# Gated linear unit ahead of the sample states, the sample states in two halves and two row groups

### What is the reference?

```python
# HGRN2: for each sequence and head, S is a 128x128 state, carried over the tokens
S = exp(blast)[..., None] * S + einsum('bshk,bshv->bhkv', kc * exp(blast - bcum), vc)
o = o * rsqrt(mean(o * o, axis=-1) + RMS_EPS)
o_hg = o * hg_norm_g * silu(gate)
# S5: y is the state space output
z = gelu(y)
o_ssm = z * sigmoid(z @ w_glu + b_glu)           # the gated linear unit
mix = concat([o_hg, o_ssm]) @ w_out              # the output projection
x = layer_norm(DN_ALPHA * x + mix)
# then PEER: queries, top 16 of product keys, and a mix of 16384 experts
```

### What does the change do?

TensorE runs the four `glu` jobs right after the last prompt state. The sample states come as pairs 0 and 1 (states 0 to 3) behind `glu`, and pairs 2 and 3 behind the first tile's `mix`. Within a pair, one state uses partitions 0 to 47 of `k_end` and `v_mask` and the other partitions 64 to 111, for which ScalarE writes the key ends of the last tile twice. ScalarE reads `o` and the key ends before it masks values, and spreads the nine masked copies over the stretch; the root of the mean squares comes after the four sigmoids. VectorE adds the states in two halves, behind the `oT` products and behind the first layer norm. GpSimd scales `s_samp` before it works on `x_tok`.

```diff
--- before.py
+++ after.py
@@ -88,7 +88,7 @@
         x_t = at("x_t", 8192, [P, DC, NT])
         z_t = at("z_t", 8192, [P, 4, SC, NCH])
         c_pow = at("c_pow", 10656, [P, 2, NPAIR, 5, 2, 16])
-        v_mask = at("v_mask", 10656, [48, 9, DHG])
+        v_mask = at("v_mask", 10656, [P, 9, DHG])
         q_peer = at("q_peer", 10656, [P, 2 * PH, NP])
         rows_v = at("rows_v", 15776, [P, DHG])
         wglu = at("wglu", 15776, [P, 4, DHG])
@@ -217,10 +217,11 @@
             JOBS += BETWEEN[h]
         JOBS += [("o", 0)] + [("kend", t) for t in range(3)]
         JOBS += [("S", 0), ("o", 1), ("S", 1), ("o", 2), ("S", 2)]
-        JOBS += [("Sb", b) for b in range(NB)]
-        JOBS += [("glu", m) for m in range(4)] + [("oT", t) for t in range(3)]
+        JOBS += [("glu", m) for m in range(4)] + [("Sb", b) for b in range(4)] + [("oT", t) for t in range(3)]
         for t in range(3):
             JOBS += [("mix", t, i) for i in range(2)]
+            if t == 0:
+                JOBS += [("Sb", b) for b in range(4, NB)]
             if t >= 1:
                 JOBS += [("x1T", t - 1, i) for i in range(2)]
         JOBS += [("x1T", 2, i) for i in range(2)]
@@ -689,19 +690,26 @@
                 if t == 0:
                     k_ends()
                 if t == 2:
-                    pe.wait_ge(vm_ready, 9)
+                    pe.wait_ge(vm_ready, 1)
                 evacuated(pe, "kend", t)
                 b = begin("S", t)
                 for hd in range(HEADS):
-                    vv = v_mask[:, 0, hd * P:(hd + 1) * P] if t == 2 else v_tok[:n, t, hd * P:(hd + 1) * P]
+                    vv = v_mask[:48, 0, hd * P:(hd + 1) * P] if t == 2 else v_tok[:n, t, hd * P:(hd + 1) * P]
                     last = mm(b[:, hd * P:(hd + 1) * P], k_end[:n, t, hd, :], vv, start=True, stop=True)
                 last.then_inc(ps_full, 1)
-            for g in range(NB):
-                b = begin("Sb", g)
-                for hd in range(HEADS):
-                    last = mm(b[:, hd * P:(hd + 1) * P], k_end[:48, 2, hd, :],
-                              v_mask[:, 1 + g, hd * P:(hd + 1) * P], start=True, stop=True)
-                last.then_inc(ps_full, 1)
+            def sample_states(pairs):
+
+                for pair in pairs:
+                    pe.wait_ge(vm_ready, 2 * pair + 3)
+                    sides = [begin("Sb", 2 * pair + i) for i in range(2)]
+                    for hd in range(HEADS):
+                        for i in range(2):
+                            rows = slice(64 * i, 64 * i + 48)
+                            last = mm(sides[i][:, hd * P:(hd + 1) * P], k_end[rows, 2, hd, :],
+                                      v_mask[rows, 1 + 2 * pair + i, hd * P:(hd + 1) * P], start=True, stop=True,
+                                      tile_position=(64 * i, 0))
+                            if hd == HEADS - 1:
+                                last.then_inc(ps_full, 1)
             pe.wait_ge(z_moved, 16 * 16)
@@ -712,6 +720,7 @@
                     last = mm(b[:, 0:NT], wglu[:, c, m * P:(m + 1) * P],
                               z_t[:, c, :, :].rearrange("p j n -> p (j n)"), start=c == 0, stop=c == 3)
                 last.then_inc(ps_full, 1)
+            sample_states((0, 1))
             for t, (t0, n) in enumerate(TILES):
                 pe.wait_ge(og_ready, t + 1)
                 transposes(("oT", t), [(o_tok[:n, t, hd * P:(hd + 1) * P], n) for hd in range(HEADS)])
@@ -729,6 +738,8 @@
                             src = ohg_t[:, c, t0:t0 + n] if c < 4 else ossm_t[:, c - 4, t0:t0 + n]
                             last = mm(b[:n, :], src, w[:, c, :], start=c == 0, stop=c == DC - 1)
                         last.then_inc(ps_full, 1)
+                    if t == 0:
+                        sample_states((2, 3))
                 else:
                     sides = [begin("mix", t, i) for i in range(2)]
                     for c in range(DC):
@@ -996,10 +1007,10 @@
                 n = min(6, NPAIR - 6 * b3)
                 A(z4[:, 6 * b3:6 * b3 + n, :], z4[:, 6 * b3:6 * b3 + n, :], ACT.Gelu_apprx_tanh).then_inc(z_ready, 1)
-            evacuated(act, "v", 2)
-            computed(act, "y", 2)
-            for g in range(9):
-                A(v_mask[:, g, :], v_tok[:48, 2, :], ACT.Copy, scale=lane[:48, g:g + 1]).then_inc(vm_ready, 1)
+            def mask_values(g):
+                p0 = 0 if g == 0 else 64 * ((g - 1) % 2)
+                A(v_mask[p0:p0 + 48, g, :], v_tok[:48, 2, :], ACT.Copy, scale=lane[:48, g:g + 1]).then_inc(vm_ready, 1)
+
             act.wait_ge(fins_ready, 1)
             def read_output(t):
@@ -1017,18 +1028,28 @@
             evacuated(act, "gate", HEADS - 1)
             for t, (t0, n) in enumerate(TILES):
                 computed(act, "kend", t)
+                if t == 2:
+                    A(k_end[64:64 + n, t, :, :], bank_of("kend", t)[:n, :].rearrange("p (h k) -> p h k", k=P), ACT.Copy)
                 readout(A(k_end[:n, t, :, :], bank_of("kend", t)[:n, :].rearrange("p (h k) -> p h k", k=P),
                           ACT.Copy), "kend", t)
+            evacuated(act, "v", 2)
+            mask_values(0)
             read_output(1)
+            mask_values(1)
+            mask_values(2)
             read_output(2)
-            act.wait_ge(ms_ready, 1)
-            A(rms[:, :], rms[:, :], ACT.Sqrt).then_inc(rms_ready, 1)
+            mask_values(3)
+            mask_values(4)
             for m in range(4):
                 computed(act, "glu", m)
                 b = bank_of("glu", m)
                 readout(A(du[:, 4 * m:4 * m + 4, :].rearrange("p a n -> p (a n)"), b[:, 0:NT], ACT.Sigmoid,
                           bias=col("bglu")[:, m:m + 1]), "glu", m)
+            act.wait_ge(ms_ready, 1)
+            A(rms[:, :], rms[:, :], ACT.Sqrt).then_inc(rms_ready, 1)
+            for g in range(5, 9):
+                mask_values(g)
             deviation(1, 0)
             for t, (t0, n) in enumerate(TILES):
                 if t < 2:
@@ -1418,11 +1439,14 @@
                 link(V.tensor_tensor(o_sq[:n, :], o_tok[:n, t, :], o_tok[:n, t, :], ALU.mult))
                 link(V.reduce_sum(rms[:n, 4 * t:4 * t + 4], o_sq[:n, :].rearrange("p (h v) -> p h v", v=P), AX))
             V.tensor_scalar(rms[:, :], rms[:, :], 1.0 / P, RMS_EPS, ALU.mult, ALU.add).then_inc(ms_ready, 1)
-            dve.wait_ge(s0_scaled, 1)
-            for g in range(NB):
-                computed(dve, "Sb", g)
-                sg = s_samp[:, g, :, :].rearrange("p h v -> p (h v)")
-                readout(V.tensor_tensor(sg, sg, bank_of("Sb", g)[:, :], ALU.add), "Sb", g)
+
+            def add_states(samples):
+                dve.wait_ge(s0_scaled, 1)
+                for g in samples:
+                    computed(dve, "Sb", g)
+                    sg = s_samp[:, g, :, :].rearrange("p h v -> p (h v)")
+                    readout(V.tensor_tensor(sg, sg, bank_of("Sb", g)[:, :], ALU.add), "Sb", g)
+
             dve.wait_ge(rms_ready, 1)
             link(V.reciprocal(rms[:, :], rms[:, :]))
             for t, (t0, n) in enumerate(TILES):
@@ -1447,6 +1471,8 @@
+            add_states(range(4))
+
             def x1_low(t):
                 for i in range(2):
@@ -1465,6 +1491,8 @@
                 for i in range(2):
                     evacuated(dve, "mix", t, i)
                 layer_norm(t, rows_ln1, 1, rows1_sem, x1_ready)
+                if t == 0:
+                    add_states(range(4, NB))
                 if t >= 1:
                     x1_low(t - 1)
             x1_low(2)
@@ -1724,18 +1752,17 @@
                 c = T2P + NS * b
                 last = G.tensor_copy(q_mask[:, 1 + b, :, c:c + NS], q_dec[:, :, 2 * P + c:2 * P + c + NS])
             last.then_inc(qm_ready, 1)
-            pool.wait_ge(rows_sem, 32)
-            for t, (t0, n) in enumerate(TILES):
-                x = x_tok[:n, t, :]
-                link(G.tensor_tensor(x, x, rows_emb[:n, 0, :], ALU.mult))
-                G.tensor_tensor(x, x, rows_emb[:n, 1, :], ALU.add).then_inc(x0_added, 1)
-
             computed(pool, "o", 2)
             tot = pre[:, :, NPROMPT:NT].rearrange("p h (b j) -> p b h j", j=NS)[:, :, :, NS - 1:NS]
             for b in range(NB):
                 last = G.tensor_tensor(s_samp[:, b, :, :], s_samp[:, b, :, :],
                                        tot[:, b, :, :].broadcast_to([P, HEADS, P]), ALU.mult)
             last.then_inc(s0_scaled, 1)
+            pool.wait_ge(rows_sem, 32)
+            for t, (t0, n) in enumerate(TILES):
+                x = x_tok[:n, t, :]
+                link(G.tensor_tensor(x, x, rows_emb[:n, 0, :], ALU.mult))
+                G.tensor_tensor(x, x, rows_emb[:n, 1, :], ALU.add).then_inc(x0_added, 1)
             def low_part(i, q):
                 pool.wait_ge(hi_ready, 8 * i + (q + 1))
```

### Where does the old version spend its time?

How to read it: one execution, slowest core, us unless ns; L and a number is a source line. 1 busy time by engine, 2 the same in 40 slices (tenths; PEclk the granted TensorE clock), 3 DMA queues, 4 the chain that set the end, 5 groups by cost and what they waited for, 6 DMA issues and landing times.

```text
span 1218.0 us, 25310 instructions
## 1 busy us (share of the span) xinstructions
PE 1164.7 (96%) x8561; PEld 1107.0 (91%) x8561; DVE 784.5 (64%) x1698; ACT 556.7 (46%) x1002; POOL 820.2 (67%) x617
## 2 busy tenths in 40 slices
PE   6999976989999999999999999999999999999995
PEld 4776874479899999999999999999999999999995
DVE  6999834439999999342899999953333333333336
ACT  4530131045576676776333333354555545455552
POOL 5505644067688888887555555588888888888884
PEclk9999977989999999999999999999999999999998
DMA  6512533044344445444333333344544454454542
GB/s 220 160 34 107 167 97 118 1 173 138 120 157 171 157 159 169 171 156 163 129 105 120 121 109 115 119 153 161 172 158 170 161 167 169 158 172 157 170 163 83
DMA packets 63767, 172.55 MB, mean 142 GB/s; under 512 B 10144, under 2 KB 19488, under 8 KB 63600
## 3 DMA queue, kind: packets, MB, share of 16 engines
q1 hardware_dynamic: 63728, 172.07, 42.1%
HBM read 167.11 MB, written 3.69 MB: 140 GB/s over the span
## 4 chain that ended last, share of the span: by engine, by line
PE 92%; DVE 2%; POOL 2%; SPq 1%; DMA 1%; issue 1%; ACT 1%; DVEq 0%; POOLq 0%
PE bank L850 33%; PE bank L756 26%; PE bank L826 13%; PE bank L539 6%; PE bank L812 5%; PE bank L730 2%; PE bank L613 1%; PE bank L561 1%; PE bank L774 1%; SPq L451 1%; PE bank L712 1%; POOL s_samp L1736 1%; POOL x_tok L1730 1%; DMA rows_emb<-in_rows 1%; PE bank L632 1%
## 5 line engine op out<-in xcount | busy, mean ns | idle before, releaser
L1742 POOL TENSOR_TENSOR parts<-raw,parts 128x512 fp32r<-128x512 f32 x544 | 719.6, 1328 | 283.6 <-ACT parts L907 282.2
L907 ACT ACTIVATE parts<-raw 128x512 fp32r<-128x512 f32 x544 | 343.5, 632 | 453.3 <-PE bank L850 199.0
L850 PE MATMUL bank<-w_hi,parts 128*128 128x288 f32 x2016 | 400.8, 295 | 0.0
L850 PEld LDWEIGHTS bank<-w_hi,parts 128*128 128x128 f32 x2016 | 322.6, 188 | 0.0
L756 PE MATMUL bank<-xw,parts 128*128 128x288 f32 x2304 | 311.4, 297 | 2.2 <-issue 1.1
L756 PEld LDWEIGHTS bank<-xw,parts 128*128 128x128 f32 x2304 | 310.0, 189 | 3.3 <-issue 3.2
L850 PE MATMUL bank<-w_lo,parts 128*128 128x288 f32 x1008 | 296.8, 294 | 0.0
L1616 DVE TENSOR_TENSOR w_lo<-store,w_hi 128x288 fp32r<-128x288 f32 x116 | 140.5, 1211 | 228.4 <-ACT w_hi L1091 228.4
L850 PEld LDWEIGHTS bank<-w_lo,parts 128*128 128x128 f32 x1008 | 189.0, 188 | 0.0
L826 PE MATMUL bank<-xw,parts 128*128 128x288 f32 x1152 | 171.2, 300 | 0.0
L826 PEld LDWEIGHTS bank<-xw,parts 128*128 128x128 f32 x1152 | 156.1, 188 | 0.0
(11 more groups left out here) (316 smaller groups left out, 1010.0 us busy)
## 6 DMA issues: line engine op xcount, KB each, us to landing
raw<-in_blocks SPq DMA_DIRECT2D x272, 512.0 KB, 3.2
w_ring<-in_w_in SPq DMA_DIRECT2D x5, 2048.0 KB, 8.8
w_ring<-in_w_out SPq DMA_DIRECT2D x2, 2048.0 KB, 7.6
s_samp<-in_state SPq DMA_DIRECT2D x8, 256.0 KB, 6.9
rows_ln<-in_rows SPq DMA_DIRECT2D x4, 512.0 KB, 5.0
out_hg_sample<-s_samp SPq DMA_DIRECT2D x8, 256.0 KB, 3.7
wglu<-in_w_glu SPq DMA_DIRECT2D x1, 1024.0 KB, 10.0
rows_emb<-in_rows SPq DMA_DIRECT2D x2, 512.0 KB, 6.9
```

The source lines that it names most:

```text
L850: last = mm(v_bank(c)[:, 0:NP], vv, w[:, s, :], start=first and (a, w) == (0, w_hi), stop=False, skip_group_check=True)
L907: A(parts[:, q % 4, 0, :], raw[:, s % 4, (q % 2) * 512:(q % 2 + 1) * 512], ACT.Copy).then_inc(hi_ready, 1)
L1742: G.tensor_tensor(parts[:, q % 4, 1, :], raw[:, q // 2 % 4, (q % 2) * 512:(q % 2 + 1) * 512], parts[:, q % 4, 0, :].bitcast(F32), ALU.subt ...
```

### How long did it take before?

| | |
|---|---|
| time, median of 3 runs | 1219.55 us (1219.23 to 1220.08) |
| the profiled execution | 1219.73 us, its span 1218.0 us |
| busy share of the span | PE 96%, DVE 64%, ACT 46%, POOL 67% |
| mean granted TensorE clock | 0.979 of full speed |
| TensorE busy and granted clock, 155 to 165 us | 6.21 us, 0.52 |
| the same, 165 to 175 us | 8.74 us, 0.97 |
| the same, 175 to 185 us | 9.66 us, 0.54 |
| the same, 185 to 196 us | 0.09 us, 0.50 |
| the same, 196 to 208 us | 11.50 us, 0.84 |
| the same, 208 to 220 us | 11.85 us, 1.00 |
| the chain that ended last | PE 92%, DVE 2%, POOL 2% |

### Faster or slower?

New time over old: 0.9899, so faster.

The changed kernel takes 1207.33 us (median of 4 runs, 1207.06 to 1208.28) against 1219.39 us for the kernel before, run beside it: a ratio of 0.9899, 95% interval 0.9883 to 0.9914, that is 12.1 us less. The profiled execution has a span of 1205.5 us (1218.0 before) at a mean granted clock of 0.985 (0.979 before).

What follows compares the result with a forecast made beforehand. Between 157 and 252 us a serial chain through four engines, not TensorE's work, bounds the kernel. Projection 15 us earlier, less 2.5 us for states and about 2 us for the clock: net 10.5 us, so 1209 us, between 1201 and 1215.

Steps and rivals of the forecast that it cites:

- The wait of TensorE before the gated linear unit: TensorE's 11.3 us stand-still, until sample states are scaled and read, lies on the path; the unit will run right behind the states.
- the first state product's wait of 4.4 us: Key ends no longer behind nine masked copies (5.6 us on ScalarE): this wait should go, last state product ending near 169 us.
- VectorE, held up by GpSimd's work on the residual, sets the projection's start, at 193 us: Before the output projection: VectorE sets a start between 188 and 198 us, likely 193, 15 us earlier than 208.15.
- the sum: Projection's start: 170 + 10 + 2 for root and reciprocal, then 2 to 6 us for o_tok, 3.5 to 8 for ossm_t.
- That GpSimd's residual work is what stretches VectorE's operations: VectorE's squares took 2.2 us each against 0.69 us for like operations, because each ran to the end of a GpSimd operation.
- Costs on the other side: Inside the projection: four other states, paired in row groups, 2.5 us; low clock at its start, about 2 us.
- The strongest way to the other side: Clock stays low through half of the 27.7 us projection of the first two tiles, costing 14 us; kernel ends at 1223 us.
- The gain is kept to the end: Net 10.5 us is kept to the kernel's end, since TensorE runs nearly unbroken from 252 us on.

### Why was the prediction right, and which of its sizes were off?

The main cause of the 12.1 us is that the output projection starts 15.1 us earlier (193.05 us for 208.15). Before, a chain of 13.1 us stood between GpSimd's last operation (195.05 us) and the projection: VectorE added the sample states' products, which TensorE's wait of 11.3 us hung on, and only then came the gated linear unit. In the changed kernel the projection starts 1.8 us behind GpSimd's last operation, which ends at 191.23 us: 11.3 us less of chain, and 3.8 us from an earlier end.

Two parts of the change are shown to carry this. Lifting the wait by GpSimd's order alone, in the kernel before (sample states scaled ahead of the residual), gave 7.0 us (1212.66 us beside 1219.64, ratio 0.9947). In the changed kernel, that order put back cost 7.9 us (1215.25 us), and the masked copies put back ahead of the key ends cost 8.6 us (1215.93 us). The parts do not simply add up, since each moves the others against VectorE's work. The new order on TensorE is not shown to bring anything by itself: with the masked copies first and the scaling early, the projection started at 199.84 us in TensorE's old order and at 200.15 us in the new one, and the kernel took 1212.66 and 1215.93 us. With the key ends early it was not measured by itself.

- **The wait of TensorE before the gated linear unit is on the path and goes.** Right. The unit starts 28.7 us earlier and waits 0.48 us; with the wait cut short by GpSimd's order alone, the projection started 8.3 us earlier.
- **ScalarE makes the key ends before the masked copies, which saves the first state product's wait of 4.4 us.** The mechanism held, the size was too small. With the masked copies ahead of them again TensorE waited 5.49 us, the granted clock fell to 0.68 over 150 to 165 us for 1.00, and the last state product came 7.25 us later (8.4 us, if the 1.2 us are added by which that trace ran ahead until the wait). The prediction took the last state product to end near 169 us; it ended at 166.7 us, in a trace that ran 1.2 us late up to there. That `o` of the last tile comes earlier also lets GpSimd start scaling earlier, and so end earlier.
- **VectorE, held up by GpSimd's work on the residual, sets the projection's start, at 193 us.** The mechanism held and the start was met (193.05 us), but the number is partly luck, as the terms of the sum were off and cancelled. The terms as given add up to 187.5 to 196 us, and the middle of that is 192. The squares of `o` began 2 us earlier than the sum had it (167.77 for 170 us). Squares and sums were put at 10 us, as beside the residual's long operations; they took 5.4 us (167.77 to 173.15 us), since GpSimd was scaling states then, and it was mostly GpSimd that gave way: its eight scalings took 9.43 us for 8.08. The root and the reciprocal were put at 2 us and took 4.8 us, for a wait that the sum did not have: in the new order ScalarE computes the root only behind the four sigmoids, so the reciprocal waited 4.58 us and came at 177.74 us, where the sum had about 182 us. Then scaling `o_tok` took 7.9 us, above the 2 to 6 us of the forecast, and the products of the unit (`ossm_t`) 6.5 us (185.84 to 192.3 us), inside the 3.5 to 8. The gated output behind them, 0.7 us until the projection starts, had no term.
- **That GpSimd's residual work is what stretches VectorE's operations** was read from three squares that took 2.38, 2.01 and 2.01 us. They were said to run to the end of a GpSimd operation; each ended about 0.55 us behind one (the first at 176.85 us, for 176.30). The cause is now shown: with that work left out the three `o_tok` operations took 1.9 us, and with the work only moved behind VectorE's critical stretch the kernel took 1195.49 us, 12 us less than the changed kernel. As much as the change gained was still lost there. In all five kernels that have the residual beside this stretch of VectorE's, the projection starts 1.3 to 2.4 us behind GpSimd's last operation: at 193.05 us for 191.23 in the changed kernel, 191.77 for 190.51 with one row group, 199.84 for 197.46 with GpSimd's order alone in the kernel before, 199.36 for 198.09 with that order put back, and 200.15 for 198.87 with the masked copies first. The Trainium skill, page "SBUF — State Buffer", section "SBUF: two separate sides", says that a VectorE instruction with two SBUF inputs and a GpSimd instruction that reads SBUF exclude each other on a shared pair of ports, whichever starts first holding it for its whole instruction. The traces agree on which operations are held: with two SBUF operands 8.05 us for 1.89, with one operand in PSUM 4.87 us beside a busy GpSimd and beside an idle one. In one run the hold lasted over several instructions of GpSimd, as told below.
- **Costs on the other side: 2.5 us for the second half of the states, between the tiles of the projection, and 2 us for the clock at its start.** Measured 2.0 us and 1.7 us. Row groups hold the first down: with one row group the same half took 3.83 us.
- **The strongest way to the other side, a clock that stays low through half of the projection,** did not come true: it was 0.99 over 196 to 208 us.
- **The gain is kept to the end.** Right: 11.4 us at the start of the expert stream, 12.1 us at the end. The net was put at 10.5 us; the first 120 products of the stream gave another 1.1 us, as the clock came back sooner, for which the prediction had no term.

### What carries over to other kernels?

When a wait is lifted, ask next which engine sets the following step and what runs beside it: here as much again as the change gained was lost to GpSimd's elementwise work beside VectorE operations with two SBUF operands, and one more wait, which puts that work beside the projection, gave another 12 us. Place GpSimd's work where VectorE reads PSUM or has slack. And price a wait of TensorE by what follows it too: here a wait of 5.5 us was followed by matmuls at the lower clock, which lost 2.75 us more.

### What did the runs show of the hardware?

- Which of the two engines is held is not fixed by the operation. Beside the eight scalings of the states, VectorE's three squares took 1.54, 0.70 and 0.69 us (0.68 to 0.69 us beside an idle GpSimd), and the scalings stretched to 9.43 us from 8.08. With the scalings put behind the residual's work they took 8.34 us, and a VectorE operation of 32 elements (0.21 us by itself) lasted 8.32 us, over the last residual operation and most of them. Why it did not get in sooner was not found out.
- With one SBUF operand and one in PSUM, VectorE's eight adds of 128x512 took 4.87 us whether GpSimd worked on the residual or stood idle.
- With 48 rows in each of two row groups, 32 products of 128 columns took 2.06 us for 3.83 us in one row group.
- With TensorE waiting 5.49 us for the key ends, the granted clock of 150 to 165 us was 0.68, and eight 128-column products took 2.07 us in place of 1.06; without the wait it was 1.00.
